# Fourteen tiles of an input projection as seven pairs of seven quarter products

### What is the reference?

```python
for l in range(DEPTH):                       # DEPTH = 2
    h = rms_norm(x, norm_mix_g[l])           # 512 x 1024
    proj = h @ w_in[l]                       # 1024 x 2688
    p_r, p_m, p_g = jnp.split(proj, [RWKV_IN, RWKV_IN + MLA_IN], axis=-1)   # RWKV_IN = 1824
    o_r = rwkv7_mixer(token_shift(p_r, shift_mu[l]), ...)
    ...
def token_shift(p, mu):
    prev = jnp.concatenate([jnp.zeros_like(p[:, :1]), p[:, :-1]], axis=1)
    return p + (prev - p) * mu
```

### What does the change do?

The fourteen full tiles of `r`, `k`, `v`, the gate and the last 32 columns are taken in pairs. With the 1024 inputs cut in two and the 512 tokens cut in two, a pair is a 2x2 block product; it is made from seven products of quarters (four 128x128 weight blocks by 256 tokens) instead of eight. GpSimd forms four sums of weights for each pair, VectorE four sums of tokens once in a layer. ScalarE copies two products of each pair out of PSUM, VectorE adds up the rest in seven operations of 128x256. ScalarE then makes a copy scaled by 1 - mu, so that the shift is one VectorE operation instead of two. The products of keys and receptances with the exponentials move ahead of the block inverse, and the head sums ahead of the row tiles.

```diff
-TILE_ORDER = [12, 4, 5, 6, 7, 13, 14, 15, 8, 9, 10, 11, 0, 1, 2, 3, 16, 17, 18]
+PAIRS = [(4, 5), (6, 7), (13, 14), (8, 9), (10, 11), (0, 1), (2, 3)]
+PAIR_TURN = ("p4", "p1", "p2", "p5", "p6", "p7", "p3")
+SINGLES = [16, 17, 18]
...
+            def bank_of(x):
+                return B[(MADE[x] - 1) % 4]
...
# GpSimd
+                    def weight_sums(z):
+                        a, b = PAIRS[z]
+                        p3, p2, p4 = sum_places(z)
+                        eng.wait_ge(s_win[TILE[a][2]], 16 * layer + 16)
+                        if z == 2:
+                            eng.wait_ge(s_pj, MADE["p3", 0])
+                        elif z == 5:
+                            eng.wait_ge(s_pj, MADE["p3", 3])
+                        elif z not in (0, 3):
+                            eng.wait_ge(s_pj, MADE["p5", z - 1])
...
+                        eng.tensor_tensor(p3, quarter(0, a), quarter(0, b), ALU.subtract).then_inc(s_pw, 1)
...
+                        eng.tensor_tensor(quarter(0, b), quarter(0, b), quarter(1, b), ALU.add).then_inc(s_pw, 1)
...
+                        eng.tensor_tensor(p2, quarter(0, b), quarter(0, a), ALU.subtract).then_inc(s_pw, 1)
...
+                        eng.tensor_tensor(p4, quarter(1, a), p2, ALU.subtract).then_inc(s_pw, 1)
+                    for z in range(NPAIR):
+                        weight_sums(z)
# ScalarE
+                    def keep_products(z):
...
+                        eng.activation(part_q, bank_of(("p4", z))[:, 0:2 * P], ACT.Copy).then_inc(s_pad, 1)
+                        eng.wait_ge(s_pj, MADE["p1", z])
+                        eng.activation(part_u, bank_of(("p1", z))[:, 0:2 * P], ACT.Copy).then_inc(s_pad, 1)
...
+                    def scale(t):
...
+                        eng.activation(shd[m % 2], shp[:, m % 2, 1:SEQ + 1], ACT.Copy,
+                                       scale=kept[:, t:t + 1]).then_inc(s_pad, 1)
# VectorE
-                        v(eng.tensor_tensor(shd[:, :], shp[:, m % 2, 0:SEQ], shp[:, m % 2, 1:SEQ + 1],
-                                            ALU.subtract))
...
+                    def combine_pair_to(z, between=None):
...
+                        part("c11", z, a[:, half_a], part_u, "p2")
+                        part("u2", z, part_u, part_u, "p6")
+                        part("w", z, part_w, part_u, "p5")
+                        part("v", z, part_v, part_u, "p7")
+                        part("c22", z, b[:, half_b], part_v, "p5")
+                        part("c21", z, b[:, half_a], part_v, None)
+                        if between is not None:
+                            between()
+                        part("c12", z, a[:, half_b], part_w, "p3")
+                        shift(PAIRS[z][0])
+                        shift(PAIRS[z][1])
...
                     eng.tensor_tensor(shp[:, 0, 1:SEQ + 1], B[0][:, :], rsx, ALU.mult).then_inc(s_pad, 1)
...
+                    token_sum(t_sum[0], token_quarter(0, 1), token_quarter(0, 0), 1)
+                    token_sum(t_sum[1], token_quarter(1, 1), t_sum[0], 2)
+                    token_sum(t_sum[3], token_quarter(1, 0), t_sum[1], 3)
+                    token_sum(t_sum[2], token_quarter(1, 1), token_quarter(0, 1), 4)
...
+                    combine_pair_to(3, key_roots)
# TensorE
+                    def pair_product(what, z):
...
+                        if z == 0 and what in ("p4", "p7"):
+                            eng.wait_ge(s_h, KD + (3 if what == "p4" else 4))
+                        bank_free((what, z))
+                        for k in range(4):
+                            last = nc.tensor.matmul(bank_of((what, z))[:, 0:2 * P], w[:, k, :], h[:, k, :], start=k == 0,
+                                                    stop=k == 3)
...
+                    tile(15)
+                    for z in range(NPAIR):
+                        for what in PAIR_TURN:
+                            pair_product(what, z)
+                            if z == 3 and what == "p6":
+                                kk_sums()
+                        if z == 1:
+                            lora_pair(0)
+                        elif z == 2:
+                            lora_pair(1)
+                        elif z == 3:
+                            kk_spread()
+                        elif z == 5:
+                            early_a()
+                    for t in SINGLES:
+                        tile(t)
+                    bonus_sums()
```

More of the change, by code:

```diff
@@ L698, in half_of @@
                 return x[:, 2 * g:2 * g + 2, :].rearrange("p c (q t) -> p c q t", t=C)
-            NTILE = len(TILE_ORDER)
-            PLACE = {j: n for n, j in enumerate(TILE_ORDER)}
-            V_DONE, U3_DONE = PLACE[11] + 1, PLACE[15] + 1
+            NPAIR = len(PAIRS)
+            PRODUCTS = [("tile", 12), ("tile", 15)]
+            PRODUCTS += [(x, z) for z in range(NPAIR) for x in PAIR_TURN]
+            PRODUCTS += [("tile", t) for t in SINGLES] + [("rows", t) for t in range(NT)]
+            MADE = {x: n + 1 for n, x in enumerate(PRODUCTS)}
@@ new lines, in build @@
+            COMBINE_TURN = ("c11", "u2", "w", "v", "c22", "c21", "c12")
+            COMBINED = {(x, z): 7 * z + n + 1 for z in range(NPAIR) for n, x in enumerate(COMBINE_TURN)}
+            COPIES = [("pad", 12), ("tile", 15), ("scaled", 12)]
+            for z in range(NPAIR):
+                COPIES += [("p4", z), ("p1", z), ("scaled", PAIRS[z][0]), ("scaled", PAIRS[z][1])]
+            COPIES += [("tile", t) for t in SINGLES] + [("rows", t) for t in range(NT)]
+            COPIED = {x: n + 1 for n, x in enumerate(COPIES)}
@@ new lines, in build @@
+            SHIFTED = [12] + [t for pair in PAIRS for t in pair]
+            TURN = {t: m for m, t in enumerate(SHIFTED)}
+            SUM_TURN = ("s3", "s1", "s2", "s4")
+            SUMMED = {(x, z): 4 * z + n + 1 for z in range(NPAIR) for n, x in enumerate(SUM_TURN)}
+            V_DONE, U3_DONE = MADE["p3", 4], MADE["p3", 2]
+            half_a, half_b = slice(0, 2 * P), slice(2 * P, SEQ)
+            kept = small[:, 32:47]
+            part_u, part_q = small[:, 64:320], small[:, 320:576]
@@ new lines, in build, with quarter, token_quarter @@
+            part_v, part_w = arena[:, 9216:9472], arena[:, 9472:9728]
+            t_sum = [x.rearrange("p (k t) -> p k t", k=4)
+                     for x in (ahead[:, 2048:3072], arena[:, 1024:2048], arena[:, 8192:9216], arena[:, 0:1024])]
+            def bank_of(x):
+                return B[(MADE[x] - 1) % 4]
+            def quarter(i, t):
+                u0, w, unit, _s = TILE[t]
+                return ins_units[unit][:, 4 * i:4 * i + 4, u0:u0 + P]
+            def token_quarter(i, t):
+                return hT[:, 4 * i:4 * i + 4, (half_a, half_b)[t]]
@@ L704, in build, with extra, sum_places @@
+            def extra(flat, n):
+                return flat[:, 512 * n:512 * n + 512].rearrange("p (k n) -> p k n", k=4)
+            def sum_places(z):
+                if z in (0, 2):
+                    return [extra(ring_view(5, 2048, 1536), n) for n in range(3)]
+                if z in (3, 5):
+                    return [extra(ahead[:, 0:1536], n) for n in range(3)]
+                a, b = PAIRS[z - 1]
+                return [quarter(0, a), quarter(1, a), quarter(0, b)]
             XLc = ring_view(2, 2048, 2048).rearrange("p (m t) -> p m t", t=C)
@@ L772, in _, with evict @@
                     a = ach.on(eng)
[L774 to L782, removed]
-                        else:
-                            eng.activation(dest[j][0:w, :], B[n % 4][0:w, :], ACT.Copy).then_inc(s_pad, 1)
+                    def evict(t):
+                        w = TILE[t][1]
+                        eng.wait_ge(s_pj, MADE["tile", t])
+                        eng.activation(dest[t][0:w, :], bank_of(("tile", t))[0:w, :], ACT.Copy).then_inc(s_pad, 1)
@@ new lines, in scale_pair, with lora_out @@
+                    def scale_pair(z):
+                        eng.wait_ge(s_pc, COMBINED["c12", z])
+                        scale(PAIRS[z][0])
+                        scale(PAIRS[z][1])
+                    def lora_out(z):
+                        for n in range(2):
+                            c = 2 * z + n
+                            eng.wait_ge(s_ap, c + 1)
+                            eng.activation(X4[:, c, :], B[4 + 2 * n][:, :], ACT.Tanh, scale=0.5,
+                                           bias=half0[:, 4 + c:5 + c]).then_inc(s_ta, 1)
+                            eng.wait_ge(s_wp, c + 1)
+                            eng.activation(X3[:, c, :], B[5 + 2 * n][:, :], ACT.Tanh, scale=0.5,
+                                           bias=half0[:, c:c + 1]).then_inc(s_th, 1)
@@ L805, in _ @@
                     eng.wait_ge(s_pad, 1)
-                    evict(1)
+                    evict(15)
                     eng.wait_ge(s_col, 16 * layer + 16)
                     eng.activation(half0[:, 0:8], colp[:, COLS["w0"]:COLS["w0"] + 8], ACT.Copy, scale=0.5)
```

(108 more changed lines are left out.)

89 lines of the change are left out of this document (55 added, 34 removed).

### Where does the old version spend its time?

The page is one execution under the profiler, slowest core; times in us unless marked ns, Lnnn a source line. Parts: engine busy times, 40 slices in busy tenths (PEclk is TensorE's granted clock), DMA queues, the critical chain, the costliest instruction groups (busy, mean ns, idle before and its releaser), DMA issues. The chain is left out here.

```text
span 1824.2 us, 27100 instructions
## 1 busy us (share of the span) xinstructions
PE 1721.7 (94%) x11466; PEld 900.9 (49%) x11466; DVE 649.3 (36%) x1185; ACT 375.0 (21%) x703; POOL 239.4 (13%) x264
## 2 busy tenths in 40 slices
PE   8999999999999999998699999999999999999985
PEld 6445857755444443433254467686544444333322
DVE  7357566446111111111243674754551111111102
ACT  3131352254000000000212223515410000000001
POOL 3000105104000000000300001250220000000001
PEclk9999999999999999999899999999999999999998
DMA  9602106306999999999850220333299999999996
GB/s 391 214 1 47 27 11 277 135 36 284 402 427 427 427 427 429 428 427 427 317 212 1 36 36 13 139 139 139 97 396 425 427 427 426 427 428 428 429 428 238
DMA packets 90492, 494.88 MB, mean 271 GB/s; under 512 B 45646, under 2 KB 50510, under 8 KB 62736
## 3 DMA queue, kind: packets, MB, share of 16 engines
q1 hardware_dynamic: 82672, 475.45, 63.8%
q0 software_dynamic: 7632, 17.74, 2.7%
q10 hardware_dynamic: 80, 0.13, 0.0%
HBM read 465.34 MB, written 36.18 MB: 275 GB/s over the span
## 5 line engine op out<-in xcount | busy, mean ns | idle before, releaser
L2299 PE MATMUL bank<-ring,hT 128*64 128x512 f32 x2048 | 465.8, 597 | 37.3 <-DMA ring<-in_we 31.4
L2299 PEld LDWEIGHTS bank<-ring,hT 128*64 128x64 f32 x2048 | 139.6, 137 | 313.0 <-issue 249.0
L1068 PE MATMUL bank<-hT,ring 128*128 128x512 f32 (+1 forms) x576 | 250.1, 594 | 0.0
L2307 PE MATMUL bank<-ring,arena 128*64 128x512 f32 x1040 | 236.7, 597 | 11.1 <-DMA ring<-in_we 9.0
L1068 PEld LDWEIGHTS bank<-hT,ring 128*128 128x128 f32 (+1 forms) x576 | 107.7, 188 | 137.6 <-issue 136.0
L2317 POOL DMA_INDIRECT expert_rows<-arena,row_places x63 | 62.2, 988 | 846.4 <-DVE arena L2918 804.6
L2352 DVE TENSOR_TENSOR hT<-bank,colp 128x512 f32<-128x512 f32 (+1 forms) x68 | 45.2, 668 | 339.4 <-PE bank L2284 327.9
L2284 PEld LDWEIGHTS bank<-shift_in,arena 128*128 128x128 bf16 x1440 | 129.9, 98 | 62.7 <-issue 48.7
L2284 PE MATMUL bank<-shift_in,arena 128*128 128x256 bf16 (+1 forms) x1440 | 159.9, 268 | 0.0
L2732 ACT ACTIVATE arena<-bank 128x256 f32<-128x256 f32 x65 | 25.0, 384 | 606.4 <-PE bank L2270 606.4
L2307 PEld LDWEIGHTS bank<-ring,arena 128*64 128x64 f32 x1040 | 71.0, 137 | 143.7 <-issue 126.5
(11 more groups left out here) (497 smaller groups left out, 2113.0 us busy)
## 6 DMA issues: line engine op xcount, KB each, us to landing
ring<-in_we SPq DMA_DIRECT2D x193, 2048.0 KB, 22.9
ring<-in_w_in SPq DMA_DIRECT2D x6, 2048.0 KB, 19.7
expert_rows<-ring SPq DMA_DIRECT2D x1, 8448.0 KB, 25.6
ring<-in_w_out SPq DMA_DIRECT2D x4, 2048.0 KB, 9.6
ring<-in_wm SPq DMA_DIRECT2D x2, 2048.0 KB, 7.7
ring<-in_w_in SPq DMA_DIRECT2D x2, 1920.0 KB, 16.5
ring<-in_w_in SPq DMA_DIRECT2D x2, 1664.0 KB, 27.6
ring<-in_w_in SPq DMA_DIRECT2D x2, 1152.0 KB, 29.5
```

The costliest lines, as they stand in the source:

```text
L1068: last = nc.tensor.matmul(B[n % 4][0:w, :], ins_units[unit][:, k, u0:u0 + w], hT[:, k, :], start=k == 0, stop=k == KD - 1)
L2299: last = nc.tensor.matmul(bank[CAP * j:CAP * j + CAP, :], x[:, k, :], ahead_w[4 * j + k] if third else up_w(u, j, k), start=k == 0, stop=k ...
L2307: last = nc.tensor.matmul(bank[CAP * half:CAP * half + CAP, :], hid[u][:, m, :], down_w(slot, m, half), start=m == 0, stop=m == HM - 1)
```

### How long did it take before?

| what | value |
|---|---|
| median of three runs | 1829.59 us |
| the profiled execution, its span | 1825.92 us, 1824.2 us |
| busy in the span: TensorE, VectorE, ScalarE, GpSimd | 94%, 36%, 21%, 13% |
| window 35.5 to 78 us (layer 0): TensorE, VectorE, GpSimd busy | 42.50, 18.13, 0.00 us |
| window 78 to 133 us: the same | 54.51, 30.43, 0.00 us |
| window 133 to 188 us: the same | 55.00, 40.95, 2.77 us |
| granted clock of TensorE in these windows | 1.00 |
| last operation on `hT` (VectorE L350) ends | 39.99 us |
| second projection tile of layer 0 ends on TensorE, by its eviction's start | 42.78 us |
| inverse of the blocks on VectorE (L958, L960), layer 0 | 155.50 to 177.44 us |
| TensorE goes on from the projection to the recurrent part | 188.6 to 189.45 us |
| GpSimd L765 and L767 in layer 0 | 149.36 to 150.63 and 150.77 to 152.28 us |

### Did it help?

Slower: a run takes 1.3% more time than it did.

| | before | after |
|---|---|---|
| median | 1827.54 us (4 runs, 1824.27 to 1831.6) | 1851.76 us (4 runs, 1844.68 to 1856.39) |
| profiled execution's span | 1824.2 us | 1854.3 us |
| mean granted clock | 0.989 | 0.976 |
| projection of layer 0: second tile begins to recurrent part begins | 35.65 to 189.45: 153.8 us | 35.68 to 202.75: 167.1 us |
| the same in layer 1 | 926.47 to 1080.28: 153.8 us | 943.11 to 1100.87: 157.8 us |

The ratio after to before is 1.0127, with a 95% interval of 1.0106 to 1.0147: the change costs 24 us. The profiled execution after is the longest of its four.

The account below looks back on a forecast made before the run. TensorE was taken to bound the kernel where the change acts. 23 us saved, less 7 for the first pair and 8 for later stalls, gave 8 us gained: 1821.5 us, range 1811 to 1834.

Parts of the forecast that it names:

- The saving: Projections, both layers: a pair of tiles takes 12.2 us instead of 13.8; fourteen pairs give about 23 us.
- The stalls behind the first pair: Projections: TensorE waits for VectorE's later work, and GpSimd's weight sums slow VectorE; together 3 to 5 us lost a layer.
- The end: Projection's end: block inverse starts about 12 us behind the last pair, not 7, yet ends about 7 us before TensorE leaves.
- The first pair: Projection's start: pair 0 waits for the third token sum; 6 us lost in layer 0, about 1 in layer 1.
- the sum: Whole kernel: 23 us saved, less 7 and 8 us of TensorE stalls, leaves 8 us gained.
- The named risk: Projections: VectorE, slowed by GpSimd, lags at every pair, delaying the inverse past the end; 1842 us; slower by over 0.5%: 0.11.

Follow-up runs that it names:

- The kernel with the stalls out: Changed kernel with token sums before memory keys, block inverse before scaling, no GpSimd weight sums, and needless products in two gaps a layer: 1814.07 us.

### Why was the prediction wrong?

The change made the kernel 24.2 us slower (1827.5 to 1851.8); the forecast was 8 us faster.

**Main cause.** TensorE, which bounds this stage, was given 11 us less work a layer, and was then made to wait for VectorE (and, at the key factors, for ScalarE behind VectorE), and behind the waits its clock was often halved. In layer 0 of the profile, against the 153.8 us of before, worked out from the starts in TensorE's timeline: 11.2 saved; 0.6 us lost on the second tile; 7.4 us of waiting ahead of the first pair and 1.8 of half clock behind it; 1.4 at the key factors; 2.5 in pair 4; 7.1 in pair 5 and 0.9 behind it, of that 2.8 by half clock; 2.8 more at the end. That is 24.5 lost and 11.2 saved, and the stage grew by 13.3 us (35.68 to 202.75). What shows it as the cause: with GpSimd's weight sums left out, the token sums moved ahead of the memory keys, the block inverse moved back ahead of the scaling, and 3.0 us of needless products a layer at two of the gaps that were left, all quarter products in place, the kernel took 1814.1 us, 14.2 less than the kernel before. With only the two moves, and every sum in place, it took 1832.8 us, still 4.6 more than the kernel before: no whole kernel that was measured got the saving out.

**The saving was right.** A pair was forecast at 12.2 us against 13.8, and took 64.59 to 76.77. The weight loads (193 to 198 ns each) stayed hidden behind products of 256 columns, which follow each other every 216 ns.

**The stalls behind the first pair were sized too small, most of all by GpSimd beside VectorE.** The forecast had read that a subtraction of 0.69 us took 1.33 beside GpSimd, but gave all stalls behind the key factors and pairs 3 and 4 only 3 to 5 us a layer. In layer 0 they cost 11.9 us, in layer 1 some 12, half clock included. Without the weight sums, and nothing else changed, the kernel took 1836.9 us, 14.8 less. Beside the missing clock, the error was to price the sharing in general instead of laying GpSimd's four sums of pair 6 (132.3 to 141.3) on VectorE's list: they stand on the two long groups, 2.29 and 2.35 us, on which pair 5's combinations wait; these took 3.34 and 4.48. The 3.2 us between are what pair 5's stall fell by without the sums, from 4.99 to 1.81. The Trainium skill ("SBUF — State Buffer", Summary: rules for kernel authors) says that where VectorE has two inputs in SBUF and GpSimd reads SBUF, the second one to issue is blocked until the first finishes. The trace agrees: GpSimd's sum that began at 133.66, while VectorE's instruction ran until 135.73, took 3.19 us instead of 1.27, and VectorE's combinations with an input in PSUM kept their 0.42 us throughout.

**The end was the step that failed outright.** The forecast said that the block inverse "still ends about 7 us before TensorE leaves the projection", and so cost nothing. The inverse did end first, 194.4 against 199.2. But behind it came its store (4.64 us until VectorE went on) and four more operations (2.87 us), to 201.9, and the stage ends with the last engine. In the order of before, 5.5 us of scaling filled the time of the store. TensorE waited 3.6 and 3.9 us at the ends of the two projections, against 0.8 before, and behind the second ran at half clock for some 13 us. With that order put back alone both waits were 0.8 us again and the kernel took 1839.3 us, 12.5 less. The slack has to be counted to the last operation of the stage, store included, not to the end of the one that moved.

**The first pair was seen and nearly sized.** 6 us of waiting in layer 0 were forecast and 1 in layer 1; 7.4 and none were found. VectorE came to the memory keys 1 us late, since its eight operations on `hT` took 6.40 us instead of 5.39, and lost another 1 us at the second token sum (2.17 instead of 1.22), both beside GpSimd's first sums; without those the wait was 6.0 us, just as forecast. With the token sums moved ahead of the memory keys alone the kernel took 1845.6 us, 6.2 less.

**The clock was not in the sum.** Every stall was priced at its idle time, and the half clock behind it at nothing, without a reason. Filling the gaps with needless products, four in layer 0 and three in layer 1, with the waits kept, gave 1844.5 us, 7.3 less, and eight instructions behind the first gap took 1.99 instead of 3.74 us. How often the clock fell differs from one execution to the next: the changed kernel's fastest took 1844.7 us at a mean clock of 0.981, the other three 1851.6 to 1856.4 at 0.976 to 0.977.

**The named risk had the right parts in part.** It was put at 1842 us with a chance of 11%: VectorE slowed by GpSimd, and the inverse late beyond the projection's end. Not at every pair, though: pairs 1 and 2 ran without a stall. It came at the few pairs behind long VectorE work. And the end was late less by the inverse itself, which ended 4.8 us ahead of TensorE, than by the store and the bonus behind it.

**What stays open.** The four gains (14.8 without the weight sums, 12.5 with the inverse first, 7.3 with the gaps filled, 6.2 with the token sums first) overlap: they add up to 41 us, the loss is 24. Behind the projections, from the start of the recurrent part to the output projection, the profile after has 2.6 us more in layer 0, and 8.7 in layer 1, of which about 6 lie in the 13 us at half clock. The kernel with the stalls out still has 2.6 and 1.5 us more there, without that clock, and no run told why. Nor was any run made with the weight sums in place but at other times, away from VectorE's long groups; whether the saving can be had in a whole kernel is not shown.

### What carries over to other kernels?

Fewer products on the bounding engine are worth only what the engines that feed it can follow: lay the new work of each engine on its own list, in time, and ask at every bank and buffer when TensorE must wait. Two moves that take nothing from the arithmetic gave back 19 of the 24 us here, so before such a change is judged by its time, look for the wait that ends last in each stage. A stall of TensorE may cost its idle time and half speed for some microseconds behind it; idle time in the stage's end counts to the last operation of any engine.

### What did the runs show of the hardware that was not expected?

- A wait of 1.39 us can bring the clock down too: in layer 1 after the change, the one at the key factors, followed by the small products of the spread, left the next eight instructions at 3.78 us instead of 1.99. The same wait in layer 0 did not (1.99 us). In the four other kernels that kept this wait the eight instructions took 3.2 to 3.8 us in both layers; in the two kernels that filled it with needless products they took 1.99 us in both.
- How long the clock stays low differs: 3.7 us of work behind the first stall of layer 0, some 13 us behind the 3.9 us stall at the end of layer 1's projection, though TensorE was busy 6.79 of 7.00 us there, and none behind the 3.6 us stall at the same place in layer 0.
- A slow clock can hide a stall behind it, so that filling one gap lets another one show (2.03 us in pair 4 of layer 1), and a new half clock can take a stall away (the 2.04 us of pair 4 in layer 0, once the token sums came first).
- GpSimd and VectorE slow each other both ways: 1.27 us became up to 3.19 on GpSimd, and on VectorE two operations that took 2.35 us together took 4.48. Without GpSimd's sums they took 2.35 again.
